# Latent attention's element work moved between three engines, and stick-breaking's input slots computed with both halves of the input side by side

## The chip, the cores and the metric

The kernel runs on one core of a Trainium2 chip. The metric is the device time of one execution in microseconds (us). Three runs of the kernel before took 1902.14 to 1902.81 us, with a median of 1902.8.

## What is computed

One sequence of 256 tokens, 1024 wide, in float32, goes through four layers. Each layer is a feed-forward block, a mixer and a second feed-forward block, all with RMS norms and residuals. The mixers of the first two layers are a retention and a latent attention (both with an attention over 256 memory rows); those of the last two are a stick-breaking attention with a short convolution and a pooling.

```python
# mixer of layer 2 (latent attention), cut
c_q, c_kv, k_r, qm = split(h @ w_in)
q = rms_norm(c_q) @ w_uq           # 6 heads of 64 + 32, rope on the last 32
kv = rms_norm(c_kv) @ w_ukv        # 6 heads of 64 (key) + 128 (value)
k = concat(kv[..., :64], rope(k_r) for every head)
tok = softmax(q @ k.T * scale) @ v
mem_out = softmax(qm @ mk.T * scale_m) @ mv        # 4 heads of 64
x = x + rms_norm(concat(tok, mem_out) @ w_o)
# mixer of layers 3 and 4 (stick-breaking), cut
q, k, v, gate_b, gate_c, conv_h, pool_in = split(h @ w_in)
z = q @ k.T * scale                                 # 8 heads of 64, causal
a = exp(log_sigmoid(z) + sum of log_sigmoid(-z) over the keys between)
x = x + rms_norm(concat(a @ v, conv, pool) @ w_out)
```

## The kernel before

**Slots.** All weights stream through a ring of three buffers of 128x2048 elements; one filling of a buffer is a slot, numbered through the program. SyncE loads it (`raw`), an engine rounds it to a high part (`w_hi`, helper `high`), and an engine subtracts to get the low part (`w_lo`, helper `low`). As a rule ScalarE does `high` (L1091) and VectorE does `low` (L1526). A product is made of three: high weights with the high and with the low part of the input, and low weights with the high part. `take(n)` on TensorE waits for the low part of slot n.

**Two forms of a slot's product.** `gemm_cols` (L455 to L457) makes two tiles of 128 outputs by 256 tokens with 48 matmuls of 256 columns and adds up all three parts in one PSUM bank. `gemm_pair` (L471, L476), used by the feed-forward blocks, streams the high and the low half of the input side by side: 16 matmuls of 512 columns, and 16 of 256 for the low weights. It leaves two sums in PSUM, main and side, that other engines must add.

**Order.** There is no scheduler: each engine runs its own hand-written list, and semaphores with counted values join them. An instruction that waits holds back all that stands behind it on its engine.

**Latent attention** (its slots are b to b+4; b+5 to b+8 are the output weights). After slot b+2, TensorE scores memory heads 0 and 1 (`mem_step` 0), makes q from slot b+3 (L486 to L488), scores memory heads 2 and 3 (`mem_step` 2), and makes k and v from slot b+4 in six thirds, alternating two banks, with the transposes (`mem_step` 3, 5: L656) and outputs (`mem_step` 4, 6: L696) of the memory heads between them. Then q and k are transposed head by head (L919), the first two of six main heads are scored (L644), and the output product begins (L596) with the other heads between. ScalarE copies q (L1408) and k, v (L1417) out of PSUM, does the exponentials (L1214), and the copies of turned probabilities (L1222) and of turned q (L1421). VectorE does maxima (L1621), the normalisation of the probabilities (L1633, two L1636 for a head), the rotation of q (L1895 to L1900), builds k (L1931, L1932), the low part of slot b+5, and the copies of turned k (L1938). GpSimd does the high part of slot b+5 (L2143).

**Stick-breaking** (slots b to b+9). After the first two, slots 2 to 6 hold q, k and the pooling input; TensorE makes them with `gemm_cols`, and VectorE takes each out of its bank with one scale (`slot_out`, L1964). In the middle of slot 4 stand the logits of heads 0 to 3 (`logits`, L938, L942), after slot 6 the sums over keys (`pair_sums`, L954 to L956), and in the middle of slot 7 the logits of the other heads, which overwrite the banks that VectorE reads in `pair_min` (L1979). ScalarE's `logs` are Abs (L1477), Exp (L1482) and Ln (L1486); VectorE's `pair_keep` (L1992, L1995) follows. GpSimd does the pooling sums (L2152 to L2157) after `pair_keep`. Shared: `sb("rope_sw")` and `sb("rope_t")` are work buffers of the retention, free here.

Of the kernel before, what the change touches and what calls it, by code (L numbers as in the profile page):

```python
# [17 lines left out]
P = 128  # L18
S = 256
T = S // P  # L20
# [5 lines left out]
RING = 3  # L26
# [71 lines left out]
def build(nc, ins, out):  # L98
# [3 lines left out]
    with ctx:  # L102
# [93 lines left out]
        rope_t = sb("rope_t", [P, 2 * S])  # L196
        bn = sb("bn", [P, 2 * HEADS_R, 6])
# [56 lines left out]
        c_turned, c_hi_done, c_lo_done = sem("c_turned"), sem("c_hi_done"), sem("c_lo_done")  # L254
        uq_mm, uq_out, ukv_mm, ukv_out = sem("uq_mm"), sem("uq_out"), sem("ukv_mm"), sem("ukv_out")
        qk_ready, qk_turned, q_T, k_T = sem("qk_ready"), sem("qk_turned"), sem("q_T"), sem("k_T")
        s_z, s_abs, s_ln, s_lk = sem("s_z"), sem("s_abs"), sem("s_ln"), sem("s_lk")
# [183 lines left out]
        def _(pe):  # L441
# [22 lines left out]
            def gemm_pair(n, banks, at=None):  # L464

                take(n, at)
                r = n % RING
                for j in range(2):
                    for k in range(KD):
                        c = k * SC + j * P  # L470
                        mm(banks[:, j * 2 * S:(j + 1) * 2 * S], w_hi[:, r, c:c + P], h_both[:, k, :, :].rearrange("p a b -> p (a b)"),  # L471
                           start=(k == 0), stop=(k == KD - 1), skip_group_check=True)
                for j in range(2):
# [320 lines left out]
            for u, kind in enumerate(SUBLAYERS):  # L794
# [64 lines left out]
                elif kind == "mla":  # L859
# [27 lines left out]
                    mem_step(mem, 2)  # L887
# [3 lines left out]
                    for i in range(6):  # L891
                        t, c = i // 3, i % 3
                        pe.wait_ge(*((uq_out, i + 1) if i < 2 else (ukv_out, i - 1)))
                        last = gemm_rows_into(b + 4, gemm_bank[i % 2][:, 0:third], t, (2,), 3 * third, c * third, third, c_hi, c_lo)
                        last.then_inc(ukv_mm if i < 5 else slot_done, 1)
                        if i == 1:
                            pe.wait_ge(uq_out, 4)
                            mem_step(mem, 3)
                        if i == 3:
                            mem_step(mem, 4)  # L900

                    for i in range(6):
                        if i == 0:
                            pe.wait_ge(qk_ready, 1)
                        if i == 2:
                            pe.wait_ge(a_exp, 4 * MH)
                        if i == 1:
                            mem_step(mem, 5)
                        if i == 3:
                            mem_step(mem, 6)  # L910
                            pe.wait_ge(qk_ready, 2)
# [13 lines left out]
                    pe.wait_ge(q_T, 3)  # L925
                    pe.wait_ge(k_T, 3)
                    pe.wait_ge(a_lo, 2 * MH)
                    b += N_MLA
                else:
# [46 lines left out]
                    for j in (2, 3):  # L976
                        gemm_cols(b + j, next_bank())
# [9 lines left out]
                    bank = next_bank()  # L987
                    half_slot(4, 0, bank)
                    pe.wait_ge(evac, evacs[0] - 1)
                    logits((0, 1))  # L990
                    half_slot(4, 1, bank)
                    gemm_cols(b + 5, next_bank())
                    gemm_cols(b + 6, next_bank())
# [64 lines left out]
        def _(sc):  # L1058
# [219 lines left out]
            for u, kind in enumerate(SUBLAYERS):  # L1278
# [54 lines left out]
                else:  # L1333
# [49 lines left out]
                    elif kind == "mla":  # L1383
# [35 lines left out]
                        def q_copy(i):  # L1419
                            sc.wait_ge(qk_turned, i + 1)  # L1420
                            act_fn(mq_T[0:QKW, 2 * i:2 * i + 2, :], qk_banks[i][0:QKW, :].rearrange("p (a b) -> p a b", a=2), ACT.Copy).then_inc(q_T, 1)  # L1421
# [20 lines left out]
                        sc.wait_ge(hi_ready, b + 6)  # L1442
                        high(b + 6)
# [3 lines left out]
                    else:  # L1447
                        c0 = 4 * sticks
                        for j in range(2):
                            first_out(j, b, u + 1, [(s_v[:, j, s * SC:(s + 1) * SC], s, 0, SC) for s in range(2)])  # L1450
                            if j == 1:
                                row_copy()
                            high(b + j + 3)
                        high(b + 5)
                        high(b + 6)
# [13 lines left out]
                        def logs(pairs, between=lambda: None):  # L1469
# [9 lines left out]
                            between()  # L1479
                            for i in range(2):  # L1480
                                sc.wait_ge(s_abs, done + 1 + i)
                                act_fn(z_abs[:, sides[i], :], z_abs[:, sides[i], :], ACT.Exp, scale=-1.0).then_inc(s_abs, 1)  # L1482
                            for i, s in enumerate(pairs):
# [34 lines left out]
        def _(ve):  # L1518
# [198 lines left out]
            for u, kind in enumerate(SUBLAYERS):  # L1717
# [86 lines left out]
                else:  # L1804
# [82 lines left out]
                    elif kind == "mla":  # L1887
# [32 lines left out]
                        for t in range(T):  # L1920
                            ve.wait_ge(uq_out, 2 * t + 2)
                            q = q_nat[:, t, :].rearrange("p (h d) -> p h d", h=HEADS_M)
                            rotate(q[:, :, NOPE:NOPE + 16], q[:, :, NOPE + 16:QKW], t, HEADS_M)
                        v.tensor_copy(k_nat[:, 0, 0:1], q_nat[:, 0, 0:1]).then_inc(qk_ready, 1)
                        mem_step(mem, 4)
                        ve.wait_ge(ukv_out, 6)
                        ve.wait_ge(qk_ready, 1)
# [7 lines left out]
                        low(b + 5)  # L1935
                        for i in range(3):
                            ve.wait_ge(qk_turned, i + 4)
                            v.tensor_copy(mk2_T[0:QKW, 2 * i:2 * i + 2, :], qk_banks[3 + i][0:QKW, :].rearrange("p (a b) -> p a b", a=2)).then_inc(k_T, 1)  # L1938
                        mem_step(mem, 7)
                        for i in range(len(main) + 4):  # L1940
# [10 lines left out]
                    else:  # L1951
# [5 lines left out]
                        def slot_out(j):  # L1957
# [5 lines left out]
                            src = gemm_bank[(outs + j) % 2][:, :].rearrange("p (a b) -> p a b", a=2)  # L1963
# [35 lines left out]
                        low(b + 7)  # L1999
                        slot_out(5)  # L2000
                        pair_keep(0)
# [50 lines left out]
        def _(gp):  # L2052
# [22 lines left out]

            def gain_row(u, i):
# [37 lines left out]
            for u, kind in enumerate(SUBLAYERS):  # L2114
# [20 lines left out]
                elif kind == "mla":  # L2135
                    for t in range(T):
                        gp.wait_ge(c_ss, 2 * t + 2)
                        g.tensor_tensor(stat[:, 24 + 2 * t:26 + 2 * t], stat[:, 16 + 2 * t:18 + 2 * t], half[:, 0:2], ALU.pow).then_inc(c_rs, 1)
                    n = first_slot[u] + 5
                    gp.wait_ge(raw_in[n % RING], 16 * (n // RING + 1))  # L2140
                    gp.wait_ge(slot_done, n - RING + 1)
                    gp.wait_ge(hi_ready, n)
                    g.tensor_copy(w_hi[:, n % RING, :], raw[:, n % RING, :]).then_inc(hi_ready, 1)  # L2143
                elif kind == "stick":

                    gp.wait_ge(evac, 4 + N_RET + 3 + 10 * sticks + 5)
# [42 lines left out]
```

## Time and profile before

| what | value |
|---|---|
| median of the three runs | 1902.8 us |
| the profiled execution's own time | 1902.97 us |
| its span, first to last instruction | 1901.1 us |
| TensorE busy | 1891.9 us, 100% of the span |
| VectorE, ScalarE, GpSimd busy | 68%, 53%, 10% |
| latent attention, first slot to output product | 708.4 to 745.4 us |
| two stick-breaking inputs, slot 2 to slot 9 | 1162 to 1220 us, 1628 to 1686 us |

Times in the trace count from the start of the span, which is 1.9 us shorter than the execution. TensorE (PE) is busy all through, so a change moves the time by what it adds to or takes from TensorE's own work, and by the gaps in which TensorE waits. A row's duration runs to the end of the last instruction of it; since instructions overlap at their ends, the cost of a row in a chain is the distance to the start of the next.

### The profile page before, as it was taken

What the parts mean: (1) busy time and instruction counts of PE and PEld (TensorE: products, weight loads), DVE (VectorE), ACT (ScalarE), POOL (GpSimd) and SP (SyncE); (2) the same over time, 40 slices, a digit from 0 to 9 for tenths busy, and PEclk for the clock granted to TensorE, in tenths of its full rate; (3) what the DMA queues carried; (4) which work ended last, traced back from release to release, by engine and by line L of the source; (5) the groups of instructions that cost most, each with busy time, mean ns of one, the idle gap of its engine ahead of it and who ended that gap; (6) DMA issues with size and microseconds to landing.
All of it is one profiled execution on the core that took longest, in us unless ns stands there. A gap on an engine that the chain in (4) does not pass through costs nothing.

```text
span 1901.1 us, 27792 instructions
## 1 busy us (share of the span) xinstructions
PE 1891.9 (100%) x10665; PEld 1649.2 (87%) x10665; DVE 1285.9 (68%) x1330; ACT 1015.4 (53%) x1182; POOL 187.2 (10%) x162
## 2 busy tenths in 40 slices
PE   9999999999999999999999999999999999999998
PEld 8888899888888888888888889988888888988887
DVE  5866766766666678766676666776667666666665
ACT  5544574544454557644454446564455455655453
POOL 2800122100010001100010001210001000221000
PEclk9999999999999999999999999999999999999999
DMA  8655654655665543565566566465656556546552
GB/s 299 224 187 186 198 172 140 202 188 185 199 202 196 185 150 137 189 202 187 185 207 196 192 190 194 134 208 182 199 177 206 189 182 199 189 144 195 192 186 101
DMA packets 262278, 355.27 MB, mean 187 GB/s; under 512 B 9025, under 2 KB 230721, under 8 KB 262210
## 3 DMA queue, kind: packets, MB, share of 16 engines
q1 hardware_dynamic: 258754, 341.76, 55.1%
q0 software_dynamic: 3456, 12.58, 1.9%
q8 instruction: 46, 0.75, 0.2%
q14 instruction: 22, 0.18, 0.0%
HBM read 353.27 MB, written 1.05 MB: 186 GB/s over the span
## 4 chain that ended last, share of the span: by engine, by line
PE 98%; ACT 1%; issue 1%; DVE 0%; POOL 0%; DVEq 0%; POOLq 0%; ACTq 0%
PE down L596 30%; PE gate_banks L471 15%; PE up_banks L471 14%; PE gate_banks L476 8%; PE up_banks L476 7%; PE up_banks L538 5%; PE up_banks L455 4%; PE up_banks L456 3%; PE up_banks L457 3%; PE up_banks L544 2%; PE gate_banks L636 1%; PE up_banks L486 0%; PE up_banks L488 0%; PE up_banks L487 0%; PE down L954 0%
## 5 line engine op out<-in xcount | busy, mean ns | idle before, releaser
L1526 DVE TENSOR_TENSOR w_lo<-raw,w_hi 128x2048 fp32r<-128x2048 f32 x309 | 706.1, 2288 | 290.1 <-ACT w_hi L1091 290.0
L1091 ACT ACTIVATE w_hi<-raw 128x2048 fp32r<-128x2048 f32 (+1 forms) x320 | 608.7, 1902 | 212.8 <-PE down L596 177.2
L471 PE MATMUL gate_banks<-h_both,w_hi 128*128 128x512 f32 x1280 | 305.8, 391 | 0.0
L471 PEld LDWEIGHTS gate_banks<-h_both,w_hi 128*128 128x128 f32 x1280 | 235.8, 188 | 45.8
L471 PE MATMUL up_banks<-h_both,w_hi 128*128 128x512 f32 x1152 | 273.9, 390 | 0.0
L596 PE MATMUL down<-w_hi,m_hi 128*128 128x512 f32 x832 | 269.2, 395 | 0.2 <-issue 0.2
L596 PE MATMUL down<-w_lo,m_hi 128*128 128x512 f32 x832 | 265.7, 390 | 0.0
L596 PE MATMUL down<-w_hi,m_lo 128*128 128x512 f32 x832 | 265.3, 390 | 0.0
L471 PEld LDWEIGHTS up_banks<-h_both,w_hi 128*128 128x128 f32 x1152 | 215.8, 188 | 44.6
L596 PEld LDWEIGHTS down<-w_hi,m_lo 128*128 128x128 f32 x832 | 156.3, 188 | 33.2
L596 PEld LDWEIGHTS down<-w_lo,m_hi 128*128 128x128 f32 x832 | 156.4, 188 | 32.9
L596 PEld LDWEIGHTS down<-w_hi,m_hi 128*128 128x128 f32 x832 | 150.8, 189 | 26.4 <-issue 0.9
L476 PEld LDWEIGHTS gate_banks<-h_both,w_lo 128*128 128x128 f32 x1280 | 164.1, 191 | 6.2
L1285 ACT ACTIVATE big<-up_banks 128x512 f32<-128x512 f32 x72 | 43.2, 600 | 233.8 <-PE up_banks L476 233.8
L476 PE MATMUL gate_banks<-h_both,w_lo 128*128 128x256 f32 x1280 | 166.1, 283 | 0.0
L2063 POOL TENSOR_TENSOR stat<-stat,minus_half 128x1 f32<-128x1 f32 x24 | 13.3, 553 | 1458.5 <-ACT stat L1073 1458.5
L476 PEld LDWEIGHTS up_banks<-h_both,w_lo 128*128 128x128 f32 x1152 | 147.7, 191 | 5.6
L476 PE MATMUL up_banks<-h_both,w_lo 128*128 128x256 f32 x1152 | 149.5, 283 | 0.0
L455 PE MATMUL up_banks<-h_both,w_hi 128*128 128x256 f32 x512 | 147.0, 287 | 0.0
L456 PE MATMUL up_banks<-h_both,w_hi 128*128 128x256 f32 x512 | 145.0, 283 | 0.0
L457 PE MATMUL up_banks<-h_both,w_lo 128*128 128x256 f32 x512 | 145.0, 283 | 0.0
L1743 DVE TENSOR_TENSOR big<-up_banks,big 128x512 f32<-128x512 f32 x72 | 49.8, 691 | 121.9 <-ACT big L1285 121.9
(248 smaller groups left out, 2112.1 us busy)
## 6 DMA issues: line engine op xcount, KB each, us to landing
raw<-in_ffn_w_gu SPq DMA_DIRECT2D x88, 1024.0 KB, 5.1
raw<-in_ffn_w_down SPq DMA_DIRECT2D x88, 1024.0 KB, 4.9
raw<-in_ffn_w_gate SPq DMA_DIRECT2D x44, 1024.0 KB, 5.3
raw<-in_ffn_w_up SPq DMA_DIRECT2D x44, 1024.0 KB, 5.3
raw<-in_w_in SPq DMA_DIRECT2D x20, 1024.0 KB, 5.7
raw<-in_ret_w_in SPq DMA_DIRECT2D x13, 1024.0 KB, 5.3
raw<-in_w_o SPq DMA_DIRECT2D x8, 1024.0 KB, 5.0
raw<-in_w_out SPq DMA_DIRECT2D x8, 1024.0 KB, 4.9
```

What stands on the lines that cost most here:

```text
L455: mm(o, w_hi[:, r, c:c + P], hi[:, k, :], start=(k == 0), stop=False)
L456: mm(o, w_hi[:, r, c:c + P], lo[:, k, :], start=False, stop=False)
L457: last = mm(o, w_lo[:, r, c:c + P], hi[:, k, :], start=False, stop=(k == KD - 1))
L471: mm(banks[:, j * 2 * S:(j + 1) * 2 * S], w_hi[:, r, c:c + P], h_both[:, k, :, :].rearrange("p a b -> p (a b)"), start=(k == 0), stop=(k = ...
L476: last = mm(banks[:, j * 2 * S:j * 2 * S + S], w_lo[:, r, c:c + P], h_hi[:, k, :], start=False, stop=(k == KD - 1), skip_group_check=True)
L538: mm(o, a[:, k, ts], both_slots(w_hi, n, k), start=(a is hi and k == 0), stop=False)
L544: last = mm(o, hi[:, k, ts], both_slots(w_lo, n, k), start=False, stop=(k == KD - 1))
L596: last = mm(down[t][:, c * 512:(c + 1) * 512], a[:, k0 + j, ts], w[:, r, j * D + c * 512:j * D + (c + 1) * 512], start=(first and j == 0 a ...
L1091: act_fn(w_hi[:, r, 0:width], raw[:, r, 0:width], ACT.Copy).then_inc(hi_ready, 1)
L1285: act_fn(dst, parts[:, :, 1, :], ACT.Copy).then_inc(s, 1)
L1526: v.tensor_tensor(w_lo[:, r, 0:width], raw[:, r, 0:width], w_hi[:, r, 0:width].bitcast(f32), ALU.subtract).then_inc(lo_ready, 1)
L1743: v.tensor_tensor(sums, up_parts[:, :, 0, :], up_side, ALU.add).then_inc(up_out, 1)
```

## The change

In the two stick-breaking mixers slots 2 to 6 are made by `gemm_pair`, alternating the two halves of PSUM that the feed-forward blocks use for gate and up. ScalarE copies the side sums out (`slot_side`), VectorE adds main and side and then scales (`slot_out`, now two instructions). The logits of heads 0 to 3 stand between the two halves of slot 4's pair. The high part of slot 7 is GpSimd's. In latent attention GpSimd rotates q, makes the low part of slot b+5 and the high part of slot b+6; VectorE copies thirds 2 and 3 of k, v; ScalarE copies two of three turned k; the scores of memory heads 2 and 3 stand behind the first two thirds of k, v.

```diff
 # TensorE, latent attention
                     last.then_inc(slot_done, 1)
-                    mem_step(mem, 2)
...
                         if i == 1:
+                            mem_step(mem, 2)
                             pe.wait_ge(uq_out, 4)
                             mem_step(mem, 3)
...
                         if i == 0:
-                            pe.wait_ge(qk_ready, 1)
+                            pe.wait_ge(q_rot, 2)
...
-                    pe.wait_ge(q_T, 3)
-                    pe.wait_ge(k_T, 3)
+                    pe.wait_ge(q_T, 5)
                     pe.wait_ge(a_lo, 2 * MH)
 # TensorE, stick-breaking
+                    def pair_slot(j, between=lambda: None):
+                        if j > 2:
+                            pe.wait_ge(evac, e0 + j - 1)
+                        evacs[0] += 1
+                        gemm_pair(b + j, pair_banks[j % 2], between=between)
...
+                    pair_slot(2)
+                    pair_slot(3)
+                    pair_slot(4, first_logits)
+                    pair_slot(5)
+                    pair_slot(6)
                     pair_sums(0)
 # ScalarE, latent attention
-                        mem_step(mem, 0)
-                        sc.wait_ge(slot_done, b + 4)
                         for t in range(T):
+                            head_exp(mem[t])
+                            sc.wait_ge(slot_done, b + 4)
                             for c in range(2):
                                 act_fn(q_nat[:, t, c * half:(c + 1) * half], uq_banks[2 * t + c][:, 0:half], ACT.Copy).then_inc(uq_out, 1)
...
-                        kv_out(2)
                         head_exp(mem[2])
-                        kv_out(3)
                         head_exp(mem[3])
+                        sc.wait_ge(ukv_out, 4)
                         kv_out(4)
...
-                        sc.wait_ge(hi_ready, b + 6)
-                        high(b + 6)
+                        q_copy(4)
+                        q_copy(5)
+                        sc.wait_ge(hi_ready, b + 7)
 # ScalarE, stick-breaking
+                        def slot_side(j):
+                            sc.wait_ge(slot_done, b + j + 1)
+                            if j >= 4:
+                                sc.wait_ge(evac, outs + j - 1)
+                            act_fn(sides_of[j % 2], (gate_parts, up_parts)[j % 2][:, :, 1, :], ACT.Copy).then_inc(s_side, 1)
...
-                        logs((0, 1), lambda: high(b + 7))
+                        logs((0, 1), lambda: slot_side(4))
+                        slot_side(5)
+                        sc.wait_ge(hi_ready, b + 8)
                         high(b + 8)
+                        slot_side(6)
 # VectorE, latent attention
-                        for t in range(T):
-                            ve.wait_ge(uq_out, 2 * t + 2)
-                            rotate(q[:, :, NOPE:NOPE + 16], q[:, :, NOPE + 16:QKW], t, HEADS_M)
+                        for i in (2, 3):
+                            ve.wait_ge(ukv_mm, i + 1)
+                            v.tensor_copy(kv_nat[:, i // 3, (i % 3) * third:(i % 3 + 1) * third], gemm_bank[i % 2][:, 0:third]).then_inc(ukv_out, 1)
...
-                        low(b + 5)
...
+                        ve.wait_ge(lo_ready, b + 6)
                         for i in range(len(main) + 4):
                             soft_step(main, i, late)
 # VectorE, stick-breaking
+                            if j < 7:
+                                ve.wait_ge(s_side, 5 * sticks + j - 1)
+                                src = sides_of[j % 2]
+                                link(v.tensor_tensor(src, (gate_parts, up_parts)[j % 2][:, :, 0, :], src, ALU.add))
 # GpSimd, latent attention; the stick mixers begin with high(first_slot[u] + 7)
                     n = first_slot[u] + 5
+                    gp.wait_ge(hi_ready, n + 1)
+                    gp.wait_ge(lo_ready, n)
+                    g.tensor_tensor(w_lo[:, n % RING, :], raw[:, n % RING, :], w_hi[:, n % RING, :].bitcast(f32), ALU.subtract).then_inc(lo_ready, 1)
+                    high(n + 1)
```

The order of the instructions at three places (names as in the trace; `big` holds most of the work buffers).

GpSimd in latent attention, before:

```order
L2138 TENSOR_TENSOR stat<-stat,minus_half 128x2 [waits c_ss] x2
L2143 CAST w_hi<-raw 128x2048 [waits hi_ready,slot_done,raw_in2]
L2063 TENSOR_TENSOR stat<-stat,minus_half 128x1 [waits post_ss]
L2074 TENSOR_TENSOR w_lo<-raw,w_hi 128x1024 [waits slot_done,hi_ready]
L2063 TENSOR_TENSOR stat<-stat,minus_half 128x1 [waits post_ss]
```

GpSimd there, now, from the rotation of q's second half of the tokens (the same six rows for the first half stand ahead of it, behind the CAST of slot b+5):

```order
L2184 TENSOR_TENSOR big<-big,trig 128x96 [waits uq_out,q_rot]
L2185 TENSOR_TENSOR big<-big,trig 128x96
L2186 TENSOR_TENSOR big<-big,trig 128x96
L2187 TENSOR_TENSOR big<-big,trig 128x96
L2188 TENSOR_TENSOR big<-big 128x6x16 [waits pool_link]
L2189 TENSOR_TENSOR big<-big 128x6x16
L2200 TENSOR_TENSOR w_lo<-raw,w_hi 128x2048 [waits lo_ready,hi_ready,q_rot]
L2111 CAST w_hi<-raw 128x2048 [waits hi_ready,slot_done,raw_in0]
L2093 TENSOR_TENSOR stat<-stat,minus_half 128x1 [waits post_ss]
```

Twelve rotation instructions, one low part and one more high part came onto GpSimd, in a row.

VectorE in latent attention before, from the end of q's rotation:

```order
L1900 TENSOR_TENSOR big<-big 128x6x16
L1924 COPY big<-big 128x1 [waits dve_link]
L1633 RECIPROCAL sm<-sm 128x2 [waits a_exp]
L1636 TENSOR_SCALAR big<-big,sm 128x256 [waits dve_link]
L1636 TENSOR_SCALAR big<-big,sm 128x256
L1633 RECIPROCAL sm<-sm 128x2 [waits a_exp]
L1636 TENSOR_SCALAR big<-big,sm 128x256 [waits dve_link]
L1636 TENSOR_SCALAR big<-big,sm 128x256
L1931 COPY big<-big 128x6x64 [waits qk_ready,ukv_out]
```

VectorE there, now:

```order
L1951 COPY big<-up_banks 128x384 [waits ukv_mm,ukv_out]
L1951 COPY big<-up_banks 128x384 [waits ukv_mm]
L1660 RECIPROCAL sm<-sm 128x2 [waits a_exp]
L1663 TENSOR_SCALAR big<-big,sm 128x256 [waits dve_link]
L1663 TENSOR_SCALAR big<-big,sm 128x256
L1660 RECIPROCAL sm<-sm 128x2 [waits a_exp]
L1663 TENSOR_SCALAR big<-big,sm 128x256 [waits dve_link]
L1663 TENSOR_SCALAR big<-big,sm 128x256
L1957 COPY big<-big 128x6x64 [waits ukv_out]
```

Two copies out of PSUM stand where the rotation stood; the normalisation of memory heads 2 and 3 (L1663) and the building of k (L1957) follow as before.

VectorE in the first stick-breaking mixer, now, from the output of slot 4 to that of slot 6 (before, each output was one row, L1964, and slot 5's stood ahead of both `pair_keep`):

```order
L1991 TENSOR_TENSOR rope_sw<-gate_banks,rope_sw 128x512
L1994 SCALAR_TENSOR_TENSOR big<-rope_sw,row_scale 128x512
L1553 TENSOR_TENSOR w_lo<-raw,w_hi 128x2048
L2022 SCALAR_TENSOR_TENSOR big<-down,big 128x384 x2
L2025 TENSOR_TENSOR big<-big,const 128x384 x2
L1991 TENSOR_TENSOR rope_t<-up_banks,rope_t 128x512
L1994 SCALAR_TENSOR_TENSOR big<-rope_t,row_scale 128x512
L2022 SCALAR_TENSOR_TENSOR big<-down,big 128x384 x2
L2025 TENSOR_TENSOR big<-big,const 128x384 x2
L1553 TENSOR_TENSOR w_lo<-raw,w_hi 128x2048
L1991 TENSOR_TENSOR rope_sw<-gate_banks,rope_sw 128x512
L1994 SCALAR_TENSOR_TENSOR big<-rope_sw,row_scale 128x512
```

Three additions (L1991) came between slot 4's output and `pair_min`, and the scale (L1994) now reads two buffers in SBUF instead of a bank and one buffer.

## Rows read from the trace of the kernel before

**Rows 1.** The page: granted TensorE clock by slice, and the chain that ended last
```profile
PEclk9999999999999999999999999999999999999999
...
PE 98%; ACT 1%; issue 1%; DVE 0%; POOL 0%; DVEq 0%; POOLq 0%; ACTq 0%
```

**Rows 2.** Timeline of PE, first stick-breaking: start, duration, engine, line, operation, count
```profile
1162.26 0.37 PE L455 MATMUL up_banks<-h_both,w_hi 128*128 128x256 f32 x1
...
1176.82 1.14 PE L938 MATMUL down<-big 64*128 64x256 f32 x8
```

**Rows 3.** Timeline of PE in a feed-forward block: two pairs and what follows
```profile
378.66 3.79 PE L471 MATMUL up_banks<-h_both,w_hi 128*128 128x512 f32 x16
...
384.20 3.82 PE L471 MATMUL gate_banks<-h_both,w_hi 128*128 128x512 f32 x16
...
389.77 0.63 PE L596 MATMUL down<-w_hi,m_hi 128*128 128x512 f32 x2
```

**Rows 4.** Timeline of ACT, first stick-breaking: logs of heads 0 to 3
```profile
1178.22 1.51 ACT L1477 ACTIVATE big<-down 128x768 f32<-128x768 f32 x2 [2.19 <-PE down L942]
...
1183.49 1.28 ACT L1482 ACT_TABLE_LOAD   x1
1184.78 1.58 ACT L1482 ACTIVATE big<-big 128x768 f32<-128x768 f32 x2
```

**Rows 5.** Timeline of DVE, first stick-breaking, from `pair_keep` to `pair_min`
```profile
1188.55 1.02 DVE L1992 SCALAR_TENSOR_TENSOR big<-down,big 128x384 f32<-128x384 f32 x2 [0.61 <-ACT big L1486]
...
1192.55 2.29 DVE L1526 TENSOR_TENSOR w_lo<-raw,w_hi 128x2048 fp32r<-128x2048 f32 x1
1194.75 0.69 DVE L1964 SCALAR_TENSOR_TENSOR big<-up_banks,row_scale 128x512 f32<-128x512 f32 x1
1195.35 1.01 DVE L1979 SCALAR_TENSOR_TENSOR big<-down,const 128x384 f32<-128x384 f32 x2
1196.52 1.02 DVE L1979 SCALAR_TENSOR_TENSOR big<-down,const 128x384 f32<-128x384 f32 x2 [0.16 <-PE down L956]
```

**Rows 6.** Timeline of POOL and PE there: a pooling sum, the second logits
```profile
1194.85 1.02 POOL L2153 TENSOR_TENSOR big<-big 128x510 f32<-128x510 f32 x1
...
1199.29 0.92 PE L938 MATMUL down<-big 64*128 64x256 f32 x6
```

**Rows 7.** Timeline of ACT and DVE, latent attention: copies of q, a normalisation
```profile
730.45 0.72 ACT L1408 ACTIVATE big<-up_banks 128x288 f32<-128x288 f32 x2
...
736.55 0.62 DVE L1636 TENSOR_SCALAR big<-big,sm 128x256 f32<-128x256 f32 x2
```

**Rows 8.** Timeline of PE, latent attention: memory outputs, output product, third main head's scores
```profile
740.80 1.08 PE L696 MATMUL gate_banks<-upd,mv 128*64 128x256 f32 x8 [0.35 <-ACT upd L1222]
...
745.42 0.47 PE L596 MATMUL down<-w_hi,m_hi 128*128 128x512 f32 x1 [0.17 <-issue]
...
747.20 1.13 PE L644 MATMUL up_banks<-big 96*128 96x256 f32 x4 [0.15 <-ACT big L1214]
```

**Rows 9.** Groups of POOL by form: busy us, mean ns of one, idle before
```profile
L2074 POOL TENSOR_TENSOR w_lo<-raw,w_hi 128x1024 fp32r<-128x1024 f32 x10 | 24.1, 2406 | 31.2 <-ACT w_hi L1091 31.2
...
L2124 POOL TENSOR_TENSOR big<-rope_t,rope_sw 128x512 f32<-128x512 f32 x6 | 7.9, 1311 | 0.5
...
L2143 POOL CAST w_hi<-raw 128x2048 fp32r<-128x2048 f32 x1 | 2.3, 2274 | 2.9 <-PE up_banks L457 2.9
...
L2138 POOL TENSOR_TENSOR stat<-stat,minus_half 128x2 f32<-128x2 f32 x2 | 1.4, 714 | 2.5 <-ACT stat L1068 2.5
```

**Rows 10.** Timelines of POOL and DVE in retention: rotation beside a head's normalisation
```profile
254.25 1.28 POOL L2120 TENSOR_TENSOR rope_sw<-rope_sw,trig 128x512 f32<-128x512 f32 x1 [22.29 <-ACT rope_sw L1362]
255.62 1.30 POOL L2124 TENSOR_TENSOR big<-rope_t,rope_sw 128x512 f32<-128x512 f32 x1
...
255.04 2.02 DVE L1636 TENSOR_SCALAR big<-big,sm 128x256 f32<-128x256 f32 x2
```

**Rows 11.** Timeline of PE at the start of the kernel: matmuls before the first product
```profile
9.80 2.72 PE L773 MATMUL up_banks<-h_both 128*128 128x512 f32 x6
```

More of the change, by code:

```diff
@@ L196, in build @@
         rope_t = sb("rope_t", [P, 2 * S])
+        sides_of = [buf[:, :].rearrange("p (a b) -> p a b", a=2) for buf in (rope_sw, rope_t)]
         bn = sb("bn", [P, 2 * HEADS_R, 6])
@@ L462, in gemm_cols, with gemm_pair @@
                 cols_of(n, bank).then_inc(slot_done, 1)
-            def gemm_pair(n, banks, at=None):
+            def gemm_pair(n, banks, at=None, between=lambda: None):
                 take(n, at)
@@ L472, in gemm_pair @@
                            start=(k == 0), stop=(k == KD - 1), skip_group_check=True)
+                between()
                 for j in range(2):
@@ L975, in _, with first_logits @@
                     spread_scale(u)
-                    for j in (2, 3):
-                        gemm_cols(b + j, next_bank())
+                    e0 = evacs[0] - 2
+                    pair_banks = (gate_banks, up_banks)
+                    def pair_slot(j, between=lambda: None):
[3 more added lines that the diff above has]
+                        gemm_pair(b + j, pair_banks[j % 2], between=between)
+                    def first_logits():
+                        pe.wait_ge(evac, evacs[0] - 1)
+                        logits((0, 1))
                     def half_slot(j, tile, bank):
@@ L1482, in logs @@
                                 act_fn(z_abs[:, sides[i], :], z_abs[:, sides[i], :], ACT.Exp, scale=-1.0).then_inc(s_abs, 1)
+                            between()
                             for i, s in enumerate(pairs):
@@ L1999, in _ @@
                         low(b + 7)
+                        pair_keep(0)
                         slot_out(5)
-                        pair_keep(0)
                         pair_keep(1)
@@ L2074, in low_first_half, with high @@
                 g.tensor_tensor(w_lo[:, r, h], raw[:, r, h], w_hi[:, r, h].bitcast(f32), ALU.subtract).then_inc(low_begun, 1)
+            def high(n):
+                gp.wait_ge(raw_in[n % RING], 16 * (n // RING + 1))
+                gp.wait_ge(slot_done, n - RING + 1)
+                gp.wait_ge(hi_ready, n)
+                g.tensor_copy(w_hi[:, n % RING, :], raw[:, n % RING, :]).then_inc(hi_ready, 1)
             def gain_row(u, i):
@@ L2138, in _, with rotate @@
                         g.tensor_tensor(stat[:, 24 + 2 * t:26 + 2 * t], stat[:, 16 + 2 * t:18 + 2 * t], half[:, 0:2], ALU.pow).then_inc(c_rs, 1)
+                    high(first_slot[u] + 5)
+                    def rotate(x1, x2, t):
+                        tmp = [rt[:, j, :].rearrange("p (a b) -> p a b", a=HEADS_M) for j in range(4)]
+                        at = S + 16 * t
+                        c = trig[:, 0:1, at:at + 16].broadcast_to([P, HEADS_M, 16])
+                        s = trig[:, 1:2, at:at + 16].broadcast_to([P, HEADS_M, 16])
+                        g.tensor_tensor(tmp[0], x1, c, ALU.mult)
+                        g.tensor_tensor(tmp[1], x2, s, ALU.mult)
+                        g.tensor_tensor(tmp[2], x1, s, ALU.mult)
+                        link(g.tensor_tensor(tmp[3], x2, c, ALU.mult))
+                        g.tensor_tensor(x1, tmp[0], tmp[1], ALU.subtract)
+                        g.tensor_tensor(x2, tmp[2], tmp[3], ALU.add).then_inc(q_rot, 1)
+                    gp.wait_ge(c_xn, T)
+                    for t in range(T):
+                        gp.wait_ge(uq_out, 2 * t + 2)
+                        q = q_nat[:, t, :].rearrange("p (h d) -> p h d", h=HEADS_M)
+                        rotate(q[:, :, NOPE:NOPE + 16], q[:, :, NOPE + 16:QKW], t)
+                        gp.wait_ge(q_rot, t + 1)
                     n = first_slot[u] + 5
[L2140 to L2143, printed above, removed]
+                    gp.wait_ge(hi_ready, n + 1)
+                    gp.wait_ge(lo_ready, n)
+                    g.tensor_tensor(w_lo[:, n % RING, :], raw[:, n % RING, :], w_hi[:, n % RING, :].bitcast(f32), ALU.subtract).then_inc(lo_ready, 1)
+                    high(n + 1)
                 elif kind == "stick":
+                    high(first_slot[u] + 7)
                     gp.wait_ge(evac, 4 + N_RET + 3 + 10 * sticks + 5)
```

30 lines of the change are left out of this document (13 added, 17 removed).

## The prediction

> **What bounds the kernel.** I read the page first. The chain that ended last is TensorE for 98%, and the granted clock stands at its full level in every slice [rows 1]. So a change counts by what it does to TensorE's own instructions and to the gaps in which TensorE waits. Then I read the timelines of the two stages that the edit touches. In stick-breaking TensorE runs without a gap from slot 2 on; in latent attention it waits a little several times, 0.35 us ahead of the memory outputs and 0.15 to 0.17 us later [rows 8]. There is thus little to win from shorter waits, and something to lose from longer ones. The sum is made against the profiled execution, 1902.97 us, which is 0.2 us above the median.
>
> **Stick-breaking, TensorE.** Before, two and a half slots lie between 1162.26 and 1176.82 [rows 2]: 5.82 us for a slot of 48 matmuls. A pair with the same weights takes (389.77 - 378.66) / 2 = 5.555 us [rows 3], since it has 32 matmuls for the same columns. Five slots give 5 x 0.27 = 1.3 us for each mixer. The logits move by 0.2 us: two pairs and two thirds of a third end at 1162.26 + 14.8 = 1177.0.
>
> **Stick-breaking, the way out of the bank.** Slot_out becomes a copy by ScalarE, an addition and a scale. With two PSUM areas in turn, TensorE returns to an area a whole slot later (5.5 us), and the three steps need about 2 us (0.6 for the copy, an estimate from 1.51 for two of 768 columns [rows 4]; 0.75 and 0.6 for the two on VectorE, as the step of 0.60 after 1194.75 [rows 5]). Slots 2, 3 and 4 cost TensorE nothing.
>
> The point to look at is the second logits, in the middle of slot 7, which wait for `pair_min` to have read the banks. Before, `pair_min` ended at 1196.52 + 1.02 = 1197.54 and the logits came at 1199.29 [rows 5, 6]: 1.75 us to spare. Now TensorE comes there 1.3 us earlier, at 1198.0. VectorE's run starts with slot 4's output, when ScalarE has done Abs, the table load, Exp and the side copy: 1178.4 + 1.45 + 1.3 + 1.6 + 0.6 = 1183.4 [rows 4]. From there VectorE has no pause: three outputs of 1.35, two low parts of 2.2, two `pair_keep` of 2.0 (4.0 for both from 1188.55 to 1192.55), both `pair_min` 2.0 [rows 5]. That is 14.45 us and ends at 1197.85, a margin of 0.15 us. Then comes GpSimd: its pooling sum starts when VectorE's low part ends (1194.85 beside 1194.75 [rows 5, 6]), lasts 1.02 us, and the scale of slot 6, which now reads two buffers in SBUF, starts in the middle of it. What that does is bounded by nothing and by 1.0 us; rows 10 (below) show such an operand blocked to the end, which leaves about 0.5 us here. So the logits wait 0.1 to 0.9 us, and I take 0.55. After that TensorE is the last in every wait, as before, so this is lost. A mixer gains 1.3 - 0.55 = 0.75 us, both **1.5 us** (ends: 2.6 and 0.6). The high part of slot 7 on GpSimd (2.3 us [rows 9]) lies in a stretch where VectorE waits for slot 4, and costs nothing; if it were late, VectorE's low part of slot 7 would be next.
>
> **Latent attention, GpSimd.** The rotation starts when ScalarE's first two copies of q are out, at 730.45 + 0.72 = 731.2 [rows 7]. No row has a GpSimd addition of 96 columns; those of 512 and 1024 columns take 1.311 and 2.406 us [rows 9], which makes 2.14 ns for a column and 0.42 us for 96. The bounds are 0.2 us (columns alone) and 0.71 us (the slowest tiny one, [rows 9]). Twelve of them take 5.0 us and end at 736.2; q's transposes wait for that, but they also wait for the copy of the fifth third of k, v, at about 738, so it is hidden up to 0.55 us for one. Then the low part of slot b+5 holds GpSimd for 1.311 + 1536 x 0.00214 = 4.6 us, to 740.8, and the high part of slot b+6 for 2.3 us, to 743.1.
>
> **Latent attention, VectorE against GpSimd.** This decides. In retention a GpSimd addition of 512 columns runs from 254.25, the next from 255.62 to 256.92. A normalisation of two TENSOR_SCALARs, 0.62 us elsewhere [rows 7], lies beside them and takes 2.02 us, to 257.06 [rows 10]. So its first instruction stood still until the first addition was about done, and its second until the next one was: GpSimd slipped in between. The normalisation of memory head 2, at 736.55 before [rows 7], now comes beside an addition of 4.6 us that began at 736.2. By this row it stands to 740.6, and the cast gets in behind its first instruction or at the latest ahead of head 3's, so head 3 ends near 743.1 + 0.6 = 743.7. TensorE then turns head 3 and makes two transposes of q, while ScalarE copies; the memory outputs start near 745.0 instead of 740.80. From there to the output product it is 4.62 us of TensorE's work without a pause [rows 8]: +4.2 us. After that the scores of the third main head no longer wait (0.15 idle and some start-up, [rows 8]), since VectorE has lost the low part of slot b+5 and two copies of turned k: -0.3 us. If the cast releases its reading early (it has one input), 0.4 us less. I take **+3.7 us**. If the rotation were later by 1 or 2 us, the addition would stand ahead of head 3 or of the building of k instead, with the same length.
>
> No row shows how long a GpSimd instruction of 2048 columns keeps VectorE out. The Trainium skill, page "SBUF — State Buffer", section "Who interferes with whom", says that VectorE and GpSimd share one pair of ports under an exclusive lock, held for the whole instruction, and that copies, TENSOR_SCALARs and operations with two inputs in SBUF can be caught. Rows 10 agree for 1.3 us; by that rule the whole 4.6 us counts, as in my sum, while a lock that is given back piece by piece would cost about half.
>
> The other moves: the scores of heads 2 and 3 come 1.6 us later than before, because ScalarE now copies q ahead of head 1's exponential, but two copies of 0.4 us left ScalarE, and the transposes of q start within 0.1 us of before. No DMA is moved; the load of slot b+8 waits for slot b+5's low part, which ends at 740.8 instead of 742.4.
>
> **Sum.** 1902.97 - 1.5 + 3.7 = 1905.2 for an execution like the profiled one, 1905.0 against the median. What a measurement can tell from no change is about 0.2%, 3.8 us; so this is the same time, leaning to slower.
>
> **Rivals.**
> *No block.* The low part on GpSimd lets VectorE's small instructions through, or starts after them. Then TensorE reaches the output product as before and gains 0.4 us after it; with 0.75 to 1.3 us for each stick-breaking mixer the time is 1899.9 to 1900.9, and with a further 1 us that I don't see below 1899.0. For it: VectorE took no harm beside any of the ten low halves [rows 9]. Against: nothing there had the form that rows 10 show blocked. 0.24, of which 0.10 is below 1899.0.
> *Slow rotation.* At 0.71 us each the twelve end at 739.8. The transposes start 1.7 us late, but the normalisations pass between short instructions, and the low part falls on the copies of turned k and the first main head. +1.5 to 2.5 us instead of 3.7: 1903.5. 0.14.
> *The clock falls, slower than before.* While VectorE stands, TensorE has nothing to do for some 4 us, in one piece or two. Before, its gaps were below 1 us and the clock never fell [rows 1]. At the start of the kernel, where it waits for its first data, six matmuls of 512 columns stand 0.43 us apart [rows 11], against 0.23 in a pair [rows 3]: the lower of the two levels, 1.2 against 2.4 GHz. If the wait lets the clock fall, the 6 us of work that follow run at that level for a part: up to 6 us more, half of it 3 us: 1908. It decides from the point at which the wait is one piece. 0.18. The Trainium skill, "TensorE: Matmul & The Clock Gate", "The HAM clock gate", has the throttled level as the state of an idle engine; no row here shows a fall.
> *My sum* has the remaining 0.44; 0.09 of that, with a full block by the cast and 1 us at the logits, lies above 1906.6.
>
> **How the numbers follow.** Faster by over 0.2% (below 1899.0): 0.10. Slower (above 1906.6): 0.18 + 0.09 = 0.27. The rest, 0.63, is no change. The range leaves out the outer halves of the first and third rivals: 1899.5 to 1908.0; the likeliest case's own is 1903.5 to 1906.6.
>
> **What would show it.** A matmul of 512 columns in slots 2 to 6 and 5.55 us for a slot; a wait ahead of the second logits below 1 us in both mixers; in latent attention a normalisation of 4 to 6 us beside GpSimd's low part, and TensorE's output product at 749 instead of 745. The prediction is wrong if that normalisation takes 0.6 us, if q's transposes wait for GpSimd, or if the granted clock falls below 1.

## The result and the profile after

The kernel before takes 1902.71 us in the median of 15 runs (1902.14 to 1903.12), the changed kernel 1906.58 us (1905.91 to 1907.34). The ratio is 1.0020, with a 95% interval of 1.0013 to 1.0027: 3.9 us more; the interval excludes 1, and no run of either kernel lies among the other's. It stands at the 0.2% (1906.6 us) up to which the forecast spoke of no change. The forecast was 1905.0 within 1899.5 to 1908.0, as no change that leans to slower. The profiled execution of the changed kernel took 1906.09 us with a span of 1904.3 us.

The two halves of the change went opposite ways. **Stick-breaking** became shorter by 0.9 us in each mixer, **latent attention** longer by some 5 us. Times of after are 0.14 us later than those of before when latent attention begins.

The page of the changed kernel still shows a granted clock of at least nine tenths in every slice and a chain of TensorE; a slice is 48 us long and hides what follows. Against [rows 1]:

```profile
PEclk9999999999999999999999999999999999999999
...
PE 98%; DVE 1%; issue 0%; ACT 0%; POOL 0%; DVEq 0%; POOLq 0%; ACTq 0%
```

VectorE is in the chain with 1%, where it had 0%. The chain itself, restricted to 736 to 752 us, says with what (shares by line, then start, us, what):

```profile
by line: DVE big L1663 37.5%; PE down L923 14.4%; PE up_banks L648 12.0%; PE down L660 11.2%; PE gate_banks L700 7.5%; PE down L600 7.2%; DVE big L1951 5.8%; PE up_banks L923 5.3%; issue 0.7%; DVE sm L1660 0.5%
...
736.74 6.00 DVE big L1663 x2
```

L1663 is the normalisation of memory head 2, two TENSOR_SCALARs that took 0.62 us before [rows 7]. The timelines of GpSimd and of VectorE after show what stood beside it (start, duration, engine, line; the second TENSOR_SCALAR alone is the row at 740.75):

```profile
736.15 4.53 POOL L2200 TENSOR_TENSOR w_lo<-raw,w_hi 128x2048 fp32r<-128x2048 f32 x1
740.62 1.96 POOL L2111 CAST w_hi<-raw 128x2048 fp32r<-128x2048 f32 x1
```

```profile
736.55 0.16 DVE L1660 RECIPROCAL sm<-sm 128x2 f32<-128x2 f32 x1
736.74 5.98 DVE L1663 TENSOR_SCALAR big<-big,sm 128x256 f32<-128x256 f32 x2
...
740.75 1.97 DVE L1663 TENSOR_SCALAR big<-big,sm 128x256 f32<-128x256 f32 x1
...
742.84 0.62 DVE L1663 TENSOR_SCALAR big<-big,sm 128x256 f32<-128x256 f32 x2
```

The first of the two ended with GpSimd's low part, the second (740.75 + 1.97 = 742.72) with GpSimd's cast. They share no buffer with those two: GpSimd works on the weights, VectorE on `big`. Head 3's normalisation, behind them, took 0.62 us again.

TensorE's timeline after, at the same place:

```profile
738.21 0.61 PE L923 MATMUL up_banks<-const,big 128*96 128x128 f32 x4 [0.21 <-ACT big L1430]
742.78 1.84 PE L660 MATMUL down<-const,big 128*128 128x128 f32 x8 [3.95 <-DVE big L1663]
744.42 1.06 PE L923 MATMUL up_banks<-const,big 128*96 128x128 f32 x4
...
746.26 1.28 PE L700 MATMUL gate_banks<-upd,mv 128*64 128x256 f32 x8
...
750.55 0.59 PE L600 MATMUL down<-w_hi,m_hi 128*128 128x512 f32 x1
```

Against [rows 8] the memory outputs came 5.5 us later and the output product 5.1 us. The wait is 3.95 us. After it the eight transposes (L660) take 1.84 us, and four more (L923) 1.06 us, where four of the same kind took 0.61 us ahead of the wait. The windows of TensorE (busy us, instructions, granted clock, DMA share, GB/s) say why:

```profile
739.00:740.00 1.00, 0.00 (x0) 1.00 0.00 0
...
742.00:743.00 1.00, 0.22 (x2) 1.00 0.74 233
743.00:744.00 1.00, 0.96 (x7) 0.64 1.00 401
744.00:745.00 1.00, 1.00 (x6) 0.50 0.93 381
745.00:746.00 1.00, 1.00 (x7) 0.50 0.06 16
746.00:747.00 1.00, 1.00 (x8) 0.65 0.00 0
747.00:748.00 1.00, 1.00 (x11) 1.00 0.00 0
```

The clock stayed at its upper level, 2.4 GHz, all through the wait, and fell to the lower one, 1.2 GHz, when TensorE was working again, for some 3.4 us. The start and the end follow from the two windows that are partly slow (0.64 and 0.65): from 743.3 to 746.7 us. So two losses lie behind one another here: a wait of 4 us, and slow work after it.

In stick-breaking the pairs are there, and the second logits (L941 at 1203.44) follow the last matmul ahead of them without a wait that the trace marks. TensorE after, first mixer:

```profile
1167.32 3.90 PE L474 MATMUL gate_banks<-h_both,w_hi 128*128 128x512 f32 x16
...
1178.53 3.81 PE L474 MATMUL gate_banks<-h_both,w_hi 128*128 128x512 f32 x16
1182.28 1.13 PE L941 MATMUL down<-big 64*128 64x256 f32 x8
...
1183.79 2.18 PE L480 MATMUL gate_banks<-h_both,w_lo 128*128 128x256 f32 x16
...
1191.37 3.82 PE L474 MATMUL gate_banks<-h_both,w_hi 128*128 128x512 f32 x16
...
1203.44 0.92 PE L941 MATMUL down<-big 64*128 64x256 f32 x6
```

From slot 2's first matmul to the second logits it is 36.12 us; before, 1199.29 - 1162.26 = 37.03 us [rows 2, 6]. VectorE and GpSimd just ahead of them:

```profile
1200.48 0.96 DVE L1994 SCALAR_TENSOR_TENSOR big<-rope_sw,row_scale 128x512 f32<-128x512 f32 x1
1201.36 1.94 DVE L2009 SCALAR_TENSOR_TENSOR big<-down,const 128x384 f32<-128x384 f32 x4
```

```profile
1199.86 1.03 POOL L2212 TENSOR_TENSOR big<-big 128x510 f32<-128x510 f32 x1
```

The scale that GpSimd's pooling sum overlaps takes 0.96 us instead of 0.69, and `pair_min` (L2009) ends at 1203.30, 0.14 us ahead of the logits.

### The profile page after: what moved, and what is told of

It reads as the page before. It is cut to its first block, busy times and chain, and to the rows that moved or that the text cites. A ratio compares the mean times of both kernels' runs of the same rounds, so it can differ in the third digit from the quotient of the medians.

```text
span 1904.3 us, 27500 instructions
## 1 busy us (share of the span) xinstructions
PE 1892.0 (99%) x10505; PEld 1641.6 (86%) x10505; DVE 1293.8 (68%) x1326; ACT 1016.0 (53%) x1189; POOL 202.7 (11%) x178
## 4 chain that ended last, share of the span: by engine, by line
PE 98%; DVE 1%; issue 0%; ACT 0%; POOL 0%; DVEq 0%; POOLq 0%; ACTq 0%
PE down L600 30%; PE gate_banks L474 16%; PE up_banks L474 15%; PE gate_banks L480 9%; PE up_banks L480 8%; PE up_banks L542 5%; PE up_banks L458 3%; PE up_banks L459 2%; PE up_banks L460 2%; PE up_banks L548 2%; PE gate_banks L640 1%; PE up_banks L490 0%; PE up_banks L492 0%; PE up_banks L491 0%; PE down L957 0%
## 5 line engine op out<-in xcount | busy, mean ns | idle before, releaser
L474 PE MATMUL gate_banks<-h_both,w_hi 128*128 128x512 f32 x1376 | 328.8, 391 | 0.0
L474 PEld LDWEIGHTS gate_banks<-h_both,w_hi 128*128 128x128 f32 x1376 | 253.3, 188 | 49.4
L474 PE MATMUL up_banks<-h_both,w_hi 128*128 128x512 f32 x1216 | 289.2, 390 | 0.0
L474 PEld LDWEIGHTS up_banks<-h_both,w_hi 128*128 128x128 f32 x1216 | 227.4, 188 | 46.9
L480 PEld LDWEIGHTS gate_banks<-h_both,w_lo 128*128 128x128 f32 x1376 | 176.3, 191 | 6.8
L480 PE MATMUL gate_banks<-h_both,w_lo 128*128 128x256 f32 x1376 | 178.7, 283 | 0.0
L480 PE MATMUL up_banks<-h_both,w_lo 128*128 128x256 f32 x1216 | 157.7, 283 | 0.0
L1306 ACT ACTIVATE m_hi<-big 128x512 fp32r<-128x512 f32 x80 | 50.6, 632 | 133.8 <-DVE big L1773 107.2
L1298 ACT ACTIVATE big<-gate_banks 128x512 f32<-128x512 f32 x80 | 48.0, 601 | 106.8 <-PE gate_banks L480 106.8
L458 PE MATMUL up_banks<-h_both,w_hi 128*128 128x256 f32 x352 | 101.2, 287 | 0.0
```

What stands on the lines that cost most here:

```text
L458: mm(o, w_hi[:, r, c:c + P], hi[:, k, :], start=(k == 0), stop=False)
L1298: act_fn(dst, parts[:, :, 1, :], ACT.Copy).then_inc(s, 1)
L1306: act_fn(m_hi[:, k0:k0 + 2, :], act.rearrange("p (a b) -> p a b", a=2), ACT.Copy).then_inc(act_hi_done, 1)
```

## Experiments

**The theory:** GpSimd's low part and cast keep VectorE's normalisation out, TensorE waits 4 us for that, and the fall of the clock adds to it. **Rivals:** the rotation on GpSimd, or the later scores of heads 2 and 3, is what is late; VectorE's longer way in stick-breaking loses something too; the clock's fall is hidden. In the first four comparisons below the kernel before had a median of 1902.83 us, in the last three 1902.68 us.

**Stick-breaking alone.** The kernel before with that part of the change; the code of latent attention on all engines is the old one.

> The kernel before with the stick-breaking part of the change alone; latent attention is as before. Theory (the loss lies in latent attention alone, and TensorE does not wait at the second logits): both stick-breaking stretches are 0.9 us shorter, so the time is 1.8 us below before, near 1900.9. Rival (VectorE's longer way in stick-breaking takes a part of the loss, which the trace of one run does not show): 1902 or more.

Measured 1901.08 us (1900.76 to 1901.32; ratio 0.9991, interval 0.9982 to 1.0000), 1.75 us less than before, and no run of either kernel lies among the other's. (The intervals of these ratios reach some 1.7 us to either side; the runs of one kernel lie within 0.6 to 2.0 us of each other.) So stick-breaking gains 0.9 us a mixer and loses nothing that the trace hides. Latent attention then costs 3.87 + 1.75 = 5.62 us.

**The clock held up.** The rest of the changed kernel is as it was.

```diff
                         if i == 1:
+                            pe.wait_ge(a_exp, 4 * MH)
+                            for _ in range(16):
+                                mm(mid[0][:, :], c_hi[:, 0, 0:P], h_both[:, 0, :, :].rearrange("p a b -> p (a b)"), start=True, stop=True)
                             mem_step(mem, 5)
```

> The changed kernel with 16 matmuls of 512 columns more, into a bank that nobody reads, where TensorE waits for memory head 2. They last 3.6 us, less than the 4 us of the wait. Theory (the wait itself costs about 3 us, and the fall of the clock after it 0.9 to 1.9 us more): the granted clock stays at 1.0 through latent attention, the wait for head 2 ends where it did, and the time falls to 1904.7 to 1905.7. Rival (the clock's fall is hidden, since other engines are waited for there): within 0.3 us of the change, 1906.6, though the clock is full.

Measured 1904.65 us (1904.19 to 1905.21; ratio 1.0010, interval 1.0001 to 1.0019): 1.82 us above before instead of 3.87, just below the range, and no run of it lies among those of the change. TensorE's timeline and windows:

```profile
738.83 3.91 PE L914 MATMUL down<-h_both 128*128 128x512 f32 x16
743.09 1.38 PE L660 MATMUL down<-const,big 128*128 128x128 f32 x8 [0.35 <-DVE big L1666]
...
749.66 0.58 PE L600 MATMUL down<-w_hi,m_hi 128*128 128x512 f32 x1
```

```profile
742.00:744.00 2.00, 1.58 (x10) 1.00 0.90 268
744.00:746.00 2.00, 1.78 (x16) 1.00 0.63 256
```

The normalisation ended as late as before, and the added matmuls only filled the wait. From the transposes of head 2 to the output product it is 6.57 us instead of 7.77. The clock thus costs 3.87 - 1.82 = 2.05 us in the medians, and the wait and what else latent attention lost 5.62 - 2.05 = 3.57 us. In the two profiled executions alone it is 7.77 - 6.57 = 1.2 us: the one of the change is 0.5 us shorter than its median, the one here 0.5 us longer. So the fall of the clock is shown, and its size only as 1.2 to 2 us. The rival that the fall is hidden is out.

**The low part back on VectorE.** GpSimd keeps the rotation and the cast.

```diff
 # VectorE
                         mem_step(mem, 5)
+                        low(b + 5)
 # GpSimd
-                    gp.wait_ge(hi_ready, n + 1)
-                    gp.wait_ge(lo_ready, n)
-                    g.tensor_tensor(w_lo[:, n % RING, :], raw[:, n % RING, :], w_hi[:, n % RING, :].bitcast(f32), ALU.subtract).then_inc(lo_ready, 1)
```

> The changed kernel with the low part of slot b+5 on VectorE again, at its old place; rotation and the high part of slot b+6 stay on GpSimd. Theory (the long subtraction of GpSimd keeps VectorE's normalisation out): now only the cast of 2 us stands beside it, memory head 2 is late by about 1.4 us, head 3 by 1 us, TensorE's wait there is below 1.5 us, the clock stays full, and the time is 1901 to 1902.5. Rival (the rotation on GpSimd, or the new order of the scores, is what is late): the wait stays above 3 us and the time above 1905.

Measured 1900.87 us (1900.46 to 1901.44; ratio 0.9990, interval 0.9981 to 0.9999), a little below the range. VectorE, GpSimd and TensorE:

```profile
737.10 1.68 DVE L1663 TENSOR_SCALAR big<-big,sm 128x256 f32<-128x256 f32 x2
```

```profile
736.48 1.89 POOL L2112 CAST w_hi<-raw 128x2048 fp32r<-128x2048 f32 x1
```

```profile
739.02 1.19 PE L660 MATMUL down<-const,big 128*128 128x128 f32 x8
...
745.92 0.59 PE L600 MATMUL down<-w_hi,m_hi 128*128 128x512 f32 x1
```

The first TENSOR_SCALAR stood until the cast ended (736.48 + 1.89 = 738.37), but TensorE was busy until then, so head 2 is not late at all. With rotation, later scores and the new shares of ScalarE unchanged, the whole loss is gone: both other rivals are out.

**The cast back on ScalarE.** GpSimd keeps the low part.

```diff
 # ScalarE
                         q_copy(5)
-                        sc.wait_ge(hi_ready, b + 7)
+                        sc.wait_ge(hi_ready, b + 6)
+                        high(b + 6)
 # GpSimd
-                    high(n + 1)
```

> The changed kernel with the high part of slot b+6 on ScalarE again; the low part of slot b+5 stays on GpSimd. Theory (low part and cast each block VectorE for their whole length, one behind the other): the normalisation of memory head 2 ends near 741.2 instead of 742.7, so TensorE goes on 1.5 to 1.9 us earlier: 1904.7 to 1905.1 if the clock falls all the same, 1903.3 to 1903.8 if the shorter wait does not let it fall. Rival (the cast comes after the normalisation in any case and costs nothing): 1906.6.

Measured 1904.28 us (1903.57 to 1904.93; ratio 1.0008, interval 0.9999 to 1.0017). TensorE's timeline and windows in the profiled execution:

```profile
740.30 1.84 PE L660 MATMUL down<-const,big 128*128 128x128 f32 x8 [2.32 <-DVE big L1664]
...
748.15 0.59 PE L600 MATMUL down<-w_hi,m_hi 128*128 128x512 f32 x1
```

```profile
740.00:742.00 2.00, 1.63 (x9) 0.74 0.53 80
742.00:744.00 2.00, 2.00 (x11) 0.50 1.01 414
744.00:746.00 2.00, 2.00 (x17) 0.91 0.11 39
```

The median lies between the two cases of the expectation. In the profiled execution (1904.23 us) the clock fell after a wait of 2.3 us. Whether it stayed up in the three shortest runs (1903.57 to 1903.72; the other eight begin at 1904.16) stays open: a run's mean clock differs by 0.001 and its time by half a microsecond in kernels without a fall, too. Against the change it is 3.87 - 1.45 = 2.4 us less, of which 3.95 - 2.32 = 1.6 us is the shorter wait in the profiled executions. The cast has its own share of the loss, since the normalisation now ended at 735.88 + 4.36 = 740.24, right behind the low part (735.29 + 4.54 = 739.83).

**Short pieces.** The same work on GpSimd, in instructions of 256 columns.

```diff
-                    g.tensor_tensor(w_lo[:, n % RING, :], raw[:, n % RING, :], w_hi[:, n % RING, :].bitcast(f32), ALU.subtract).then_inc(lo_ready, 1)
-                    high(n + 1)
+                    for q in range(8):
+                        c = slice(q * SLOT // 8, (q + 1) * SLOT // 8)
+                        last = g.tensor_tensor(w_lo[:, n % RING, c], raw[:, n % RING, c], w_hi[:, n % RING, c].bitcast(f32), ALU.subtract)
+                    last.then_inc(lo_ready, 1)
...
+                    for q in range(8):
+                        c = slice(q * SLOT // 8, (q + 1) * SLOT // 8)
+                        last = g.tensor_copy(w_hi[:, n % RING, c], raw[:, n % RING, c])
+                    last.then_inc(hi_ready, 1)
```

> The changed kernel with GpSimd's low part of slot b+5 and its high part of slot b+6 as eight instructions of 256 columns each instead of one of 2048. Theory (a GpSimd instruction holds VectorE off to its own end, and VectorE gets its turn between two of them): the normalisation of memory head 2 takes 1 to 2 us instead of 6, TensorE goes on 2.5 us earlier or more, but VectorE's next eight instructions wait for a piece each, so only a part comes back: 1903.5 to 1905.5. Rival (GpSimd keeps VectorE out until it has nothing more to do, or the loss does not come from the length of its instructions): the normalisation still takes 6 us, 1906.6 or more.

Measured 1903.67 us (1902.48 to 1904.52; ratio 1.0004, interval 0.9995 to 1.0013), in the range. VectorE, TensorE and TensorE's windows:

```profile
736.49 1.09 DVE L1663 TENSOR_SCALAR big<-big,sm 128x256 f32<-128x256 f32 x2
...
737.70 1.37 DVE L1663 TENSOR_SCALAR big<-big,sm 128x256 f32<-128x256 f32 x2
738.99 0.89 DVE L1957 COPY big<-big 128x384 f32<-128x384 f32 x1
...
741.99 0.86 DVE L1641 TENSOR_TENSOR m_lo<-gate_banks,m_hi 64x256 fp32r<-64x256 f32 x2
```

```profile
743.00 1.98 PE L700 MATMUL gate_banks<-upd,mv 128*64 128x256 f32 x8 [2.35 <-DVE m_lo L1641]
```

```profile
740.00:744.00 4.00, 1.65 (x12) 0.84 0.18 37
744.00:748.00 4.00, 4.00 (x24) 0.73 0.55 225
```

The normalisation of head 2 took 1.09 us instead of 5.98, as the theory has it: VectorE comes in between two GpSimd instructions. Head 3's took 1.37 us instead of 0.62, since GpSimd's pieces now stand beside it too. But each of the eight had to wait for a piece, by 0.2 to 0.5 us (the copy of 384 columns 0.89 us instead of 0.35), so the next work in VectorE's list, the low part of the memory outputs (L1641), was late, and TensorE waited 2.35 us there instead. The clock fell here as well, by these windows from about 742.7 to 746.1 us. The runs lie in two groups, five from 1902.48 to 1902.90 us and six from 1903.67 us up, the profiled one (1904.02) among the latter. A fall in some executions and not in others would make such groups, but only one execution was profiled, so this is not shown, and the median says little of the pieces by themselves.

**The rotation alone on GpSimd**: low part and cast both back, by the edits shown for each.

> The changed kernel with low part and high part both back, on VectorE and ScalarE; GpSimd keeps the rotation of q alone. Theory (the long instructions are the whole loss, and the cast of 2 us still costs about 0.5 us of waits): normalisations of 0.6 us, no wait of TensorE above 0.5 us there, 1900.2 to 1900.7. Rival (the cast on GpSimd relieves ScalarE by as much as it blocks VectorE): 1900.8 to 1901.3.

Measured 1901.09 us (1900.34 to 1901.44; ratio 0.9991, interval 0.9982 to 1.0000): the rival's value. The normalisation takes 0.62 us again, yet the output product starts at 745.35, no more than 0.57 us earlier than with the cast on GpSimd, and the medians show nothing of it.

**VectorE made late at the second logits.** The kernel with the stick-breaking part alone, and this:

```diff
                         slot_out(6)
+                        v.tensor_tensor(sides_of[0], sides_of[0], sides_of[0], ALU.add)
                         pair_min(0)
```

> The kernel with the stick-breaking part of the change alone, and in each of its two mixers one more addition of 512 columns on VectorE (0.6 us in a chain) between slot 6's output and the minimum that the second logits wait for. It writes a buffer that is not read again. Theory (VectorE reaches that point just in time, with 0 to 0.2 us to spare): TensorE waits 0.4 to 0.6 us in each mixer, so 0.8 to 1.2 us more than 1901.1: 1901.9 to 1902.3. Rival (there is half a microsecond or more to spare): 1901.1.

Measured 1902.71 us (1902.39 to 1903.40; ratio 1.0001, interval 0.9992 to 1.0010), 1.6 us more than without it. The addition took 0.88 us, and TensorE waited:

```profile
1198.88 1.13 PE L942 MATMUL down<-big 64*128 64x256 f32 x8 [0.76 <-DVE big L2012]
```

Two times 0.8 us: nearly all of what VectorE does more there is lost, more than I had expected, since the addition itself was longer than 0.6 us. VectorE has no time to spare at this point after the change.

Three of these kernels are faster than both that were compared, by 1.6 to 2 us against before with no run among those of before: stick-breaking alone (1901.08), with the low part back (1900.87), and with the rotation alone (1901.09). Their medians lie within 0.2 us, so the runs don't order them. Latent attention's new shares are worth nothing measurable even without the block.

## Why the prediction was right, and where it was not

The time lay in the range and in the likeliest class, 1.6 us above the point. That it stayed in the class is luck: 1906.58 us stands at the class's bound (1906.6), and the likeliest case holds no fall of the clock, which came. The prediction had named a granted clock below 1 as a sign that it is wrong; by that sign its path was wrong after the wait, though the block itself was right. By its steps:

- **Pairs.** 1.3 us for each mixer was forecast; 0.9 came. An undisturbed pair took (1191.37 - 1185.81) = 5.56 us, as [rows 3] said. Slot 4's, cut by the logits, took (1185.81 - 1178.53) - (1183.79 - 1182.28) = 5.77, and slot 2's 5.65; I had not priced the cut.
- **The second logits.** A wait of 0.55 us was forecast; there is none. VectorE's chain was sized well, but GpSimd held the scale for 0.27 us, not 0.5, and TensorE came there 0.4 us later than I thought, by the last point. The late minimum shows that the margin is about nothing. That the sum came out near, 1.75 us for both mixers against 1.5, is luck: a gain 0.4 us too large and a wait 0.55 us too large cancel in the main.
- **GpSimd.** Twelve operations of 96 columns from 731.45 to 736.07 (4.6 us), 0.35 us apart, against 5.0 us; the low part 4.53 against 4.6; the cast 1.96 against 2.3. The rotation was hidden, as said.
- **The block.** It went as in the sum, instruction by instruction: the low part held the first TENSOR_SCALAR, the cast slipped in and held the second. Priced at +3.7 us, it cost 3.57 with the clock held up (1904.65 against 1901.08 with stick-breaking alone). Of the Trainium skill, "SBUF — State Buffer", "Who interferes with whom", the rule of a lock for the whole instruction agrees with 4.53 and 1.96 us here; half of that, by the other reading that I named, is out.
- **The clock: the step that failed.** I set its fall as a rival of its own with a chance of 0.18 and 3 us, and left it out of the likeliest case, since no gap before had let it fall. But that case itself contained a gap of 4 us; the fall belonged into its sum. It cost 2.05 us in the medians. The true course is the sum and the third rival together, with two thirds of the size I gave that rival. The Trainium skill, "TensorE: Matmul & The Clock Gate", "The HAM clock gate", which has the throttled level follow idleness, weighed for it; the windows above agree.
- *No block* and *Slow rotation* are refuted by the 5.98 us and by the 0.35 us of an addition.

Sum as it came, in medians: -1.75 + 3.57 + 2.05 = 3.87 us.

## What to carry to other kernels

Work handed to an idle GpSimd is not free for VectorE: look at what VectorE has to do in that stretch between buffers in SBUF, count each such instruction as late by what is left of GpSimd's, and ask whether TensorE waits for it. Where that makes a gap in TensorE like the three seen here (2.32, 2.35 and 3.95 us), add the slow work after the gap to the same sum. Shorter pieces let VectorE in, but here every one of its instructions between buffers in SBUF then waited 0.2 to 0.5 us for a piece.

## What the runs showed of the hardware

- The clock fell late, and the work after the wait paid for it. In the change it stood at 1.00 through the wait and fell 0.5 us after TensorE had begun to work again (743.3 against 742.78). With the cast back it fell 0.7 us after that point, in the short pieces 0.3 us ahead of it, in the wait itself (742.7 against 743.00). In these three profiled executions it stayed at the lower level for some 3.4 us. Waits of 2.32, 2.35 and 3.95 us let it fall in profiled executions; those of up to 0.78 us (the longest before, ahead of 738.09) did not, and none between was seen. In other executions it may last longer: of the 15 runs of the change ten list a mean granted clock of 0.997 (median 1906.70 us) and four 0.999 (1906.15 us), the profiled one among these.
- At the start of the kernel the prediction read the lower level from durations [rows 11]. The windows list a granted clock of 1.00 there, so the two disagree and no run settles it.
- GpSimd does not stop everything on VectorE. A RECIPROCAL of two columns ran its 0.16 us at 736.55 beside the low part that began at 736.15. The subtractions at 741.99 in the short pieces, with one input in PSUM, took 0.86 us as ever beside GpSimd's casts. What stood still were TENSOR_SCALARs and copies between buffers in SBUF.
